# Stick-breaking attention: the causal mask moves from a VectorE product to a TensorE matmul, and X gets a third buffer

### Which function is being tuned?

```python
z = jnp.einsum('bhqd,bhkd->bhqk', qblk, k, preferred_element_type=jnp.float32) * scale
causal = (kpos[None, :] < qpos[:, None])[None, None]
log_beta = jax.nn.log_sigmoid(z)
log_keep = jnp.where(causal, jax.nn.log_sigmoid(-z), 0.0)
suffix = lax.cumsum(log_keep, axis=3, reverse=True) - log_keep
a = jnp.where(causal, jnp.exp(log_beta + suffix), 0.0)
o = jnp.einsum('bhqk,bhkd->bhqd', a.astype(v.dtype), v)
```

### What was edited?

The mask tile sbm now holds 0 where a key counts and -1e30 where it doesn't (it held 1 and 0). In a masked step TensorE adds it to the scores with four more matmuls against the identity, into the same accumulation, before the exponential. The product E x sbm on VectorE goes, with its semaphore. X gets three buffers in place of two.

```diff
+NEVER = -1e30
-    X2 = [sb(f"X2_{i}", [128, 2, 512], BF16, e_gb) for i in range(2)]
+    X2 = [sb(f"X2_{i}", [128, 2, 512], BF16, e_gb) for i in range(3)]
...
+            masked = J >= 2 * G
             for b in range(2):
                 for h in range(2):
                     hs = slice(h * 64, (h + 1) * 64)
                     ins = e.matmul(pz[:, b, h, q0:512], lhsT=qkv_of[pi][hs, 1, kb2(J, b)],
-                                   rhs=qkv_of[pi][hs, 0, G * 512 + q0:(G + 1) * 512], start=True, stop=True)
+                                   rhs=qkv_of[pi][hs, 0, G * 512 + q0:(G + 1) * 512], start=True, stop=not masked,
+                                   skip_group_check=True)
+            if masked:
+                for b in range(2):
+                    for h in range(2):
+                        ins = e.matmul(pz[:, b, h, q0:q0 + 256], lhsT=ident[:], rhs=sbm[:, b * 256:(b + 1) * 256],
+                                       start=False, stop=True, skip_group_check=True)
             ins.then_inc(p_z, 1)
...
-            if t >= 2:
-                e.wait_ge(d_A, 2 * (t - 1))
-            e.activation(out=X2[t % 2][:, :, q0:512], in_=pc[:, :, q0:512], func=AF.Exp, scale=-1.0).then_inc(a_X, 1)
+            if t >= 3:
+                e.wait_ge(d_A, 2 * (t - 2))
+            e.activation(out=X2[t % 3][:, :, q0:512], in_=pc[:, :, q0:512], func=AF.Exp, scale=-1.0).then_inc(a_X, 1)
...
-            if J >= 2 * G:
-                e.wait_ge(d_c, 2 * t + 2)
-                ev = E[:, :, :, q0:q0 + 256]
-                e.tensor_tensor(out=ev, in0=ev, in1=sbm[:].rearrange("p (b q) -> p b q", b=2).unsqueeze(2)
-                                .to_broadcast([128, 2, 2, 256]), op=ALU.mult).then_inc(d_M, 1)
-                e.wait_ge(d_M, diag_upto[t + 1])
-            else:
-                e.wait_ge(d_c, 2 * t + 1)
+            e.wait_ge(d_c, 2 * t + 1)
...
-            keep(sbm[:, b * 256:(b + 1) * 256], [[1, 256]], -b, -2, ALU.is_gt)
+            keep(sbm[:, b * 256:(b + 1) * 256], [[1, 256]], -b, -2, ALU.is_gt, NEVER)
```

More of the change, by code:

```diff
@@ L210, in build @@
     p_v2 = sem("p_v2"); d_v2 = sem("d_v2"); p_un = sem("p_un"); a_un = sem("a_un"); d_un = sem("d_un")
-    p_z = sem("p_z"); a_E = sem("a_E"); d_M = sem("d_M"); d_c = sem("d_c"); d_F = sem("d_F"); d_B = sem("d_B"); d_G = sem("d_G"); a_sp = sem("a_sp"); p_C = sem("p_C")
+    p_z = sem("p_z"); a_E = sem("a_E"); d_c = sem("d_c"); d_F = sem("d_F"); d_B = sem("d_B"); d_G = sem("d_G"); a_sp = sem("a_sp"); p_C = sem("p_C")
     a_X = sem("a_X"); d_A = sem("d_A"); p_o = sem("p_o"); d_oB = sem("d_oB")
@@ L223, in build @@
     NS = len(steps)
-    diag_upto = [0]
-    for pi, G, J in steps:
-        diag_upto.append(diag_upto[-1] + (1 if J >= 2 * G else 0))
     run_of = [sum(1 for (_, _, J2) in steps[:i] if J2 == 0) for i in range(NS)]
@@ L890, in A @@
             e.wait_ge(a_X, t + 1)
-            e.tensor_tensor(out=E, in0=E, in1=X2[t % 2][:, :, q0:512], op=ALU.mult).then_inc(d_A, 1)
+            e.tensor_tensor(out=E, in0=E, in1=X2[t % 3][:, :, q0:512], op=ALU.mult).then_inc(d_A, 1)
         def EG(t):
@@ L1008, in pool_program, with keep @@
     def pool_program(e):
-        def keep(ap, pattern, base, cm, cmp):
+        def keep(ap, pattern, base, cm, cmp, fill=0.0):
             return e.affine_select(out=ap, in_=ap, pattern=pattern, base=base, channel_multiplier=cm,
-                                   compare_op=cmp, fill=0.0).then_inc(c_cut, 1)
+                                   compare_op=cmp, fill=fill).then_inc(c_cut, 1)
         e.dma_start(out=Wp[:], in_=wp_d[0].rearrange("(c p) e -> p c e", p=128)).then_inc(w_p, 16)
-        for tl in (ident, tri, sl, ones, dm1, sbm, bd):
+        for tl in (ident, tri, sl, ones, dm1, bd):
             e.memset(tl[:], 1.0).then_inc(c_set, 1)
+        e.memset(sbm[:], 0.0).then_inc(c_set, 1)
         e.wait_ge(c_set, 7)
```

### What does the profiler show before the change?

The page is one execution under the profiler, slowest core; times in us unless marked ns, Lnnn a source line. Parts: engine busy times, 40 slices in busy tenths (PEclk is TensorE's granted clock), DMA queues, the critical chain, the costliest instruction groups (busy, mean ns, idle before and its releaser), DMA issues.

```text
span 3048.6 us, 44628 instructions; the slowest of 8 cores (3017.1 to 3048.6 us)
## 1 busy us (share of the span) xinstructions
PE 2403.9 (79%) x13384; PEld 969.5 (32%) x13616; DVE 1875.7 (62%) x3277; ACT 1662.8 (55%) x1885; POOL 339.3 (11%) x428
## 2 busy tenths in 40 slices
PE   4787878867777677767775556899998989899999
PEld 2343433333222222212221112443433434334444
DVE  5877767772899989999999998231313222222311
ACT  5575757652899989989997997211111111111110
POOL 2211111100000000000002000203121212112100
PEclk8899889878899999999996999999999999999999
DMA  7411111001000000000025002738293937374654
GB/s 210 108 36 36 46 35 46 20 13 25 1 1 1 11 1 1 1 12 1 1 36 117 1 1 49 118 63 165 72 158 80 148 84 131 95 120 98 110 103 84
DMA packets 66757, 185.86 MB, mean 61 GB/s; under 512 B 6112, under 2 KB 18400, under 8 KB 66528
## 3 DMA queue, kind: packets, MB, share of 16 engines
q0 software_dynamic: 39200, 110.64, 22.3%
q1 hardware_dynamic: 27328, 72.37, 7.5%
HBM read 268.44 MB, written 20.97 MB: 95 GB/s over the span
## 4 chain that ended last, share of the span: by engine, by line
PE 51%; ACT 19%; issue 12%; DVE 9%; DMA 7%; DVEq 0%; ACTq 0%; POOLq 0%; SPq 0%; POOL 0%
ACT E L688 11%; PE pz L588 10%; DMA ring<-wgu 5%; PE po L569 4%; PE pc L569 4%; PE po L574 4%; PE po L303 4%; PE pc L574 4%; PE pz L447 4%; PE pz L540 3%; PE po L477 3%; PE pz L338 2%; ACT L L694 2%; PE pz L413 1%; PE po L498 1%
## 5 line engine op out<-in xcount | busy, mean ns | idle before, releaser
L688 ACT ACTIVATE E<-pz 128x2048 bf16<-128x2048 f32 (+1 forms) x288 | 518.2, 1799 | 12.5 <-PE pz L447 7.0
L891 DVE TENSOR_TENSOR E<-E,X 128x1024 bf16<-128x1024 bf16 (+1 forms) x576 | 379.3, 659 | 0.2 <-ACT X L703 0.2
L703 ACT ACTIVATE X<-pc 128x1024 bf16<-128x1024 f32 (+1 forms) x288 | 286.2, 994 | 90.5 <-PE pc L463 45.1
L588 PE MATMUL pz<-Wd,actT 128*128 128x512 bf16 x1383 | 303.9, 379 | 2.4 <-DVE actT L994 1.1
L694 ACT ACTIVATE L<-L 128x1024 bf16<-128x1024 bf16 (+1 forms) x288 | 296.1, 1028 | 4.3 <-DVE L L922 3.9
L461 PE MATMUL pc<-L,sl 128*128 128x512 bf16 (+1 forms) x478 | 185.9, 389 | 119.9 <-ACT L L694 118.1
L646 ACT ACTIVATE expS<-pz 128x768 bf16<-128x768 f32 (+1 forms) x192 | 178.4, 929 | 179.6 <-PE pz L338 179.1
L899 DVE TENSOR_SCALAR E<-E 128x1024 bf16<-128x1024 bf16 (+1 forms) x576 | 213.4, 412 | 56.4 <-ACT E L688 49.1
L994 DVE TENSOR_TENSOR actT<-po,sg 128x512 bf16<-128x512 f32 x88 | 60.9, 692 | 297.5 <-PE po L574 297.5
L463 PE MATMUL pc<-L,tri 128*128 128x512 bf16 (+1 forms) x569 | 217.8, 393 | 19.8 <-ACT L L694 17.9
L1110 POOL DMA_DIRECT2D ring<-wgu x176 | 95.7, 544 | 1148.1 <-PE pc L574 583.0
(11 more groups left out here) (129 smaller groups left out, 3788.7 us busy)
## 6 DMA issues: line engine op xcount, KB each, us to landing
ring<-wgu POOLq DMA_DIRECT2D x176, 512.0 KB, 6.0
xs<-x SPq DMA_DIRECT2D x32, 512.0 KB, 5.8
cs<-rope SPq DMA_DIRECT2D x32, 512.0 KB, 4.0
xf<-x SPq DMA_DIRECT2D x32, 512.0 KB, 8.3
out<-xf SPq DMA_DIRECT2D x32, 512.0 KB, 2.6
Wp<-w_pairs POOLq DMA_DIRECT2D x8, 768.0 KB, 7.6
Wd<-w_down POOLq DMA_DIRECT2D x2, 2816.0 KB, 42.6
oA_d<-oAt POOLq DMA_DIRECT2D x32, 128.0 KB, 2.2
```

The costliest lines, as they stand in the source:

```text
L588: ins = e.matmul(banks[ny % 2], lhsT=actT[:, fc, blk(b4)], rhs=Wd[:, fc, ts(half)], start=(fc == 0), stop=(fc == NFC - 1))
L688: e.activation(out=E2[t % 5][:, :, :, q0:512], in_=pz[:, :, :, q0:512], func=AF.Exp).then_inc(a_E, 1)
L703: e.activation(out=X2[t % 2][:, :, q0:512], in_=pc[:, :, q0:512], func=AF.Exp, scale=-1.0).then_inc(a_X, 1)
L891: e.tensor_tensor(out=E, in0=E, in1=X2[t % 2][:, :, q0:512], op=ALU.mult).then_inc(d_A, 1)
```

### How fast was the old version?

| what | value |
|---|---|
| median of 3 runs | 3057.61 us (3056.85 to 3077.73) |
| the profiled execution's own time | 3050.2 us |
| span of its slowest core | 3048.6 us |
| spans of its cores | 3017.1 to 3048.6 us |
| PE busy | 2403.9 us (79%) |
| DVE (VectorE) busy | 1875.7 us (62%) |
| ACT (ScalarE) busy | 1662.8 us (55%) |
| busy from 1200 to 1400 us, inside the stage: PE, DVE, ACT | 138.46, 185.20, 183.12 us |
| granted TensorE clock in that stretch | 0.95 |

### What was expected?

ScalarE and VectorE were taken as nearly level in the stick-breaking stage, ScalarE slightly ahead as the limit. From 3057.6 us, minus 40 us regained, plus 1 us for TensorE: about 3018 us, 8 times in 10 between 2992 and 3048 us.

### Faster or slower?

The kernel now needs 1.3% less time.

The changed kernel took 3015.1 us (median of 4 runs, 3013.17 to 3024.62), beside 3057.23 us for the kernel before (median of 4). The medians are 42 us apart; the ratio is 0.9872, with a 95% interval from 0.9842 to 0.9902, so 1.3% faster.

The account below looks back on a forecast made before the run.

Parts of the forecast that it names:

- the product's cost: Masked steps of the stick-breaking stage: mask product delays VectorE's pass F by 1.05 us, 64 times, so 67 us off VectorE.
- about half of either sum: Stick-breaking stage: 40 us come back, out of 83 us of ScalarE's waits or VectorE's 67 us.
- the "clear" limit: Stick-breaking stage: ScalarE, a little ahead of VectorE before, clearly limits once VectorE is lighter; no size of its own.
- the projection units: Units woven into the stick-breaking loop: part of the 83 us of waits sits around them and can't return; part not sized.
- The third buffer: X in the stick-breaking stage: its wait moves back one step, acting on the same 41.3 us; no separate term.
- TensorE's four matmuls: Masked steps: four 256-column matmuls, 0.40 us for four, mostly behind ScalarE's X and Ln; charged about 1 us in all.
- the way to a slower kernel: Masked steps: mask matmuls hold ScalarE up at half clock, 51 us, about 3108 us; slower by over 1% given 0.06.

### Why was the prediction right?

The prediction was 3018 us; 3015.1 us was measured. The main cause of the gain is the masked product that VectorE no longer does in the 64 masked steps. With the mask moved to TensorE alone, X still with two buffers, the stick-breaking stage fell from 1127 to 1081 us, the same as with the whole change; with the third buffer alone it fell to 1120 us only, and the kernel stood at 0.9983 of the time before (0.9965 to 1.0001). With the product gone, three X buffers and no mask matmul in its place the stage took 1087 us, so about 40 of the 46 us come without TensorE's new work. The other 6 us go together with a higher granted TensorE clock, 0.95 to 0.96 in the stage over the eight cores with the mask matmuls and 0.93 to 0.95 without them (0.91 to 0.93 in the kernel before); which part the clock has in the gain is not shown.

*VectorE's order, not only its work.* The prediction took the product's cost from the distance between two other instructions: the pass F started 0.68 us after the clamp in a plain step and 1.73 us after it in a masked one, so 1.05 us in each of 64 steps, 67 us. That mechanism was right, the size a little high: the product's 43.8 us, the idle time before it (6.5 us) and what F's wait lost (10.2 us) make 60.5 us, 0.98 us for each of the 62 products in the stretch. The product's own record, 0.71 us, would have given 45 us for 64.

*How much comes back.* The prediction took 40 us, which it called about half of either sum, the 83 us that ScalarE waited before X and the 67 us of VectorE (of the 67 us it is 60%), with the reason that ScalarE would become the limit. The stage gave back 46 to 47 us and the kernel 42 us. "Half" was a guess, so that it came so near is partly luck. The trace now has the account: of the 60.5 us freed on VectorE 14.7 us turned into longer waits of VectorE for ScalarE's exponential E, and 45.8 us left the stage. On ScalarE's side the two waits gave unlike shares: X's wait for pc lost 9.2 of 43.7 us, its wait for the buffer all of 43.1 us, of which 8.1 us came back before Ln. That ScalarE would be the "clear" limit was too strong: it is busy 1023 of 1081 us, VectorE 1006 us, so the two are still nearly level.

*The waits that stayed.* The prediction put part of X's waits down to the projection units, the matmuls for the next pair of heads that are woven into the loop. The last of the four pairs has none. In the kernel before, the pairs with units waited 12.4 us each for pc and the last pair 6.6 us, so about 17 of the 43.7 us go with the units; X's wait for its buffer was shorter in the pairs with units (8.7 us each) than in the last (15.3 us). After the change X still waits 34.5 us for pc: 9.6 us in each pair with units and 5.8 us in the last, so about 11 us go with the units, and the rest comes without them.

*The third buffer.* The prediction let it act on the same wait and gave it no term of its own. That was right, for a reason that it didn't state. With it alone X's wait for VectorE's product fell from 43.1 to 1.4 us, and Ln's wait for VectorE rose from 3.7 to 42.4 us. ScalarE waited as long as before, because VectorE was late, whichever result it owed first.

The Trainium skill, page "Perfetto Trace Analysis", section "Optimization Strategy", says that consistent bubbles on the engine that should be saturated "can mean there isn't enough SBUF/PSUM for the next tile to be allocated". The releaser of X's wait pointed that way here, but the run with the extra buffer alone doesn't bear it out: it moved the wait, and the stage lost 7 us with it and 46 us with the mask moved alone.

*TensorE's four matmuls.* The prediction charged about 1 us, since they would run behind ScalarE's X and Ln; the way to a slower kernel was that they would hold E up in each masked step, 51 us. It took 0.40 us for the four from score matmuls of the same width, which use 64 rows; the mask matmuls use 128 rows and took 0.61 us, 39 us of TensorE's time for 64 steps. Nearly all of it was hidden: on core 4 E waited 2.1 us for them from the first X to the last. With the matmuls left out the kernel stood at 0.9879 of the time before, with them at 0.9872. The charge held in its outcome and that rival falls; what the matmuls cost by themselves is not separated from the clock, which was lower without them.

### What carries over to other kernels?

When a wait names a buffer's release, look at what the engine that releases it does in its queue: if that engine is late, another buffer moves the wait to the next thing that it owes. Price an instruction in a dependent chain of one engine by how far it pushes the next instruction, and then ask how far the engine that is nearly level with it lets that come back. Work that moved to an engine with slack cost next to nothing here because it fitted between the two events that bound it, the end of one exponential and the start of the next; the timeline of one step shows that. And before a wait is put down to a buffer or to one instruction, see where in the stage it lies: some 10 us of the waits here belonged to one stretch of 20 us in which VectorE's products took twice their usual time.

### What did the runs show of the hardware?

A dependent in-place product cost more than its record. Recorded at 0.71 us, it took 0.98 us of VectorE's order: the pass behind it started 0.17 us after its end, and it had itself started 0.10 us after the end of the clamp (6.5 us for 62 products). Independent passes overlap instead: a product recorded at 0.68 us started at 1306.35, and the next pass at 1306.95, 0.60 us later. The Trainium skill, page "Perfetto Trace Analysis", section "Optimizing Scalar/DVE Operations", says that the write acknowledgement at the end of a profiled instruction overlaps with the next one. The 0.60 us agree, and in the dependent chain of the masked step this overlap was missing.

The kernel with the mask matmuls left out had a longer stage (1087 against 1081 us). TensorE's granted clock over the stage, a mean between its levels of 1.2 and 2.4 GHz (0.5 and 1.0), was 0.93 and 0.94 on cores 0 and 4 there, 0.95 with the whole change, and 0.93 and 0.92 in the kernel before. One stretch of 20 us near its start shows the lower grants, core 4 without the mask matmuls:

```profile
775.00:795.00 20.00, 14.51 (x84) 4.58 (x84) 17.72 (x40) 19.45 (x19) 0.00 (x0) 1.00 0.00 1
795.00:815.00 20.00, 15.58 (x64) 4.45 (x64) 16.47 (x35) 14.99 (x15) 0.00 (x0) 0.74 0.00 1
815.00:835.00 20.00, 13.44 (x80) 4.35 (x79) 17.13 (x37) 19.35 (x18) 0.00 (x0) 1.00 0.00 1
```

Between two stretches at the full 2.4 GHz, the first with TensorE busy 14.5 of 20 us, one that averages 0.74 has ScalarE busy 15.0 us in place of 19.4 us. The longer stage and the lower clock go together in these runs; whether the missing matmuls caused the lower clock was not tried.
